# High and low parts for the gates, the branches and the output of a token mixer, with GpSimd adding the branches

## The diff under test

Gate pairs 4 to 11, the branches and the output projection now go through `high` and `low` as the experts' weights do: their 36 units come in pairs of 1 MB, are split by ScalarE and VectorE, and each float32 matmul becomes three float32r ones. Four slots of `high` are used for this up to the fourth unit of the output projection. The other operands are split as well: the normalised input (`lat_h`, `lat_l`), the three branch outputs (`yh`, `yw`) and each tile of `mix` (`mix_h`, `mix_l`). VectorE multiplies the branches with the gates, GpSimd does the two additions of each tile, ScalarE rounds the sum and VectorE takes the low part. The output projection no longer waits for all of `mix`; its first group waits for one tile after another. `forward(0)` moves ahead of the gate pair that stood before it, the other steps of Hyena and the splits are in another order, and GpSimd issues the loads of the sorting tables and of `x` after the branches instead of after `back(1)`. The diff leaves out renamed semaphores and the address of the weights.

```diff
@@ -82,7 +82,9 @@
 FIRST_HALF = ([("ada", c) for c in range(4)] + [("in", VALUES), ("in", KEYS), ("in", QUERIES), ("ada", 4),
               ("in", OUTGATE), ("ada", 5), ("in", FOURIER), ("in", HYENA), ("in", HYENA + 1), ("ada", 6),
               ("in", HYENA + 2)]
-              + [u for i in range(5) for u in (("ada", 7 + i), ("in", GATES + i))] + [("in", GATES + 5)])
+              + [("ada", 7), ("in", GATES), ("ada", 8), ("in", GATES + 1), ("ada", 9), ("ada", 10), ("ada", 11)])
+WHOLE_GATES, SPLIT_GATES = 4, 8
+PART = {"lat": 1, "y": {2: 2, 1: 3, 0: 4}, "mix": 5}
 CHUNK_OF = {u: n for n, u in enumerate(FIRST_HALF)}
 IN_ORDER = ([("v", i) for i in range(4)] + [("k", i) for i in range(4)] + [("q", 0), ("q", 1), ("o", 0), ("o", 1)]
             + [("f", 0), ("f", 1)] + [("h", i) for i in range(6)] + [("g", i) for i in range(12)])
...
@@ -127,8 +130,12 @@
     first = {}
     for n, u in enumerate(units):
         first.setdefault(u[0:2] if u[0] in ("qkv", "wo") else u[0], n)
-    split0 = first["expert"]
-    assert split0 % NRAW % 4 == 0 and len(units) % 2 == 0
+    split0, br0, wo0, split1 = CHUNK * len(FIRST_HALF), first["branch"], first["out"], first["expert"]
+    assert len(units) % 2 == 0
+
+    def slot_of(n):
+
+        return 2 + (n - split0) % 4 if n < wo0 + 4 else (n - split1 + 2) % NHIGH
 
     with ExitStack() as ctx:
         def sb(name, shape, dt=F32):
...
@@ -248,6 +254,12 @@
         yfr = ar[:, 12288:14336].rearrange("p (f c) -> p f c", f=4)
 
         mix = rh[:, 0:2048].rearrange("p (k t) -> p k t", k=KT)
+        lat_h, lat_l = alias("lat_h", [P, KT, T], ar_at, 9216), alias("lat_l", [P, KT, T], rh_at, 0)
+        y_of = (hyc[:, 8:12, :], zfn, osig)
+        yh = [alias(f"yh{b}", [P, BT, T], *((rs_at, 2560), (rh_at, 3072), (rh_at, 2048))[b]) for b in range(3)]
+        yw = [alias(f"yw{b}", [P, BT, T], ar_at, (8192, 14352, 15376)[b]) for b in range(3)]
+        mtmp = ar[:, 13312:14336].rearrange("p (b n t) -> p b n t", b=2, n=2)
+        mix_h, mix_l = alias("mix_h", [P, KT, T], ar_at, 11264), alias("mix_l", [P, KT, T], rh_at, 0)
         silu_g = ar[:, 8192:8704].rearrange("p (t c) -> p t c", t=TT)
         hidden = ar[:, 8704:9216].rearrange("p (t c) -> p t c", t=TT)
         route = ar[:, 9216:9376]
...
@@ -454,8 +459,14 @@
             gp.wait_ge(S("hy_energy"), 1)
             decays(1)
             gp.wait_ge(S("hy_back"), 2)
+            gp.dma_start(cxf[:, 0:1920], a["masks"]).then_inc(S("masks_landed"), 16)
+            for m in range(KT):
+                gp.wait_ge(S("gated"), m + 1)
+                gp.tensor_tensor(mix[:, m, :], mix[:, m, :], mtmp[:, m % 2, 0, :], ALU.add).then_inc(S("mixed"), 1)
+                gp.wait_ge(S("mixed"), 2 * m + 1)
+                gp.tensor_tensor(mix[:, m, :], mix[:, m, :], mtmp[:, m % 2, 1, :], ALU.add).then_inc(S("mixed"), 1)
+            gp.wait_ge(S("unit_used"), wo0 - split0)
             gp.dma_start(ar[:, 10496:10766], a["moe_tables"]).then_inc(S("sort_tables"), 16)
-            gp.dma_start(cxf[:, 0:1920], a["masks"]).then_inc(S("masks_landed"), 16)
             gp.dma_start(x, a["x"].rearrange("(t p) d -> p t d", p=P)).then_inc(S("x_landed"), 16)
             gp.wait_ge(S("masks_landed"), 16)
             gp.wait_ge(S("x_landed"), 16)
@@ -601,6 +612,23 @@
                 product(bank("k", i)[:, :], lambda k: w[:, i, k, :], lambda k: hc[:, :, k, :]).then_inc(S("in_done"), 1)
                 if i == 3:
                     used()
+
+            def weights(n):
+
+                pe.wait_ge(S("low_done"), n - split0 + 1)
+                return high[:, slot_of(n), :], low[:, n % NRAW, :]
+
+            def split_gates(i):
+
+                p = bank("g", i)
+                pe.wait_ge(S("part_split"), PART["lat"])
+                for m in range(2):
+                    w = weights(split0 + 2 * (i - WHOLE_GATES) + m)
+                    for k in range(KT):
+                        for l, r in ((0, 0), (1, 0), (0, 1)):
+                            last = mm(p[:, m * T:(m + 1) * T], w[l][:, k * P:(k + 1) * P], (lat_h, lat_l)[r][:, k, :],
+                                      k == 0 and (l, r) == (0, 0), k == KT - 1 and r == 1)
+                    last.then_inc(S("unit_used"), 1)
 
             def in_pair(kind, i):
 
...
@@ -834,55 +862,65 @@
             ada_on(8)
             in_pair("g", 3)
             energy_columns(1)
+            fold_columns(8, pm[1][:, 0:8])
             spectrum(1)
             turn_channels(0)
-            fold_columns(8, pm[1][:, 0:8])
-            in_pair("g", 4)
+            ada_on(9)
             forward(0)
-            ada_on(9)
-            in_pair("g", 5)
             fold_columns(9, pm[1][:, 0:8])
+            split_gates(4)
+            ada_on(10)
+            split_gates(5)
+            fold_wide(10)
             back(0)
-            in_pair("g", 6)
-            ada_on(10)
+            ada_on(11)
+            split_gates(6)
+            fold_wide(11)
             turn_channels(1)
-            in_pair("g", 7)
-            fold_wide(10)
+            split_gates(7)
             forward(1)
-            in_pair("g", 8)
-            ada_on(11)
-            in_pair("g", 9)
-            fold_wide(11)
+            split_gates(8)
+            split_gates(9)
             back(1)
-            in_pair("g", 10)
-            in_pair("g", 11)
+            split_gates(10)
+            split_gates(11)
 
             pe.wait_ge(S("in_out"), len(IN_ORDER))
             for m in range(KT):
                 if m >= 2:
-                    pe.wait_ge(S("mixed"), m - 1)
+                    pe.wait_ge(S("gated"), m - 1)
                 for i, b in enumerate((2, 1, 0)):
                     n = 3 * m + i
-                    if n % (2 * CHUNK) == 0:
-                        if n:
-                            used()
-                        w = use(br0 + n // (2 * CHUNK)).rearrange("p b (h k) c -> p (b h) k c", h=2)
-                    if (m, b) == (0, 0):
-                        pe.wait_ge(S("hy_z"), 2)
+                    w = weights(br0 + n // 2)
+                    if m == 0:
+                        pe.wait_ge(S("part_split"), PART["y"][b])
                     dst = pd[:, 2 * (m % 2) + b // 2, (b % 2) * T:(b % 2 + 1) * T]
-                    y = (hyc[:, 8:12, :], zfn, osig)[b]
-                    last = product(dst, lambda k: w[:, n % (2 * CHUNK), k, :], lambda k: y[:, k, :], nk=BT)
-                last.then_inc(S("branched"), 1)
-            used()
-
-            pe.wait_ge(S("mixed"), KT)
+                    for k in range(BT):
+                        c = (n % 2) * 512 + k * P
+                        for l, r in ((0, 0), (1, 0), (0, 1)):
+                            last = mm(dst, w[l][:, c:c + P], (yh, yw)[r][b][:, k, :],
+                                      k == 0 and (l, r) == (0, 0), k == BT - 1 and r == 1)
+                    if n % 2:
+                        last.then_inc(S("unit_used"), 1)
+                    elif i == 2:
+                        last.then_inc(S("mixer_done"), 1)
+
             for c in range(2):
-                await_chunk(pe, wo0 + c)
-                w = half_chunk(wo0 + c)
                 for t in range(TT):
-                    product(pd[:, 2 * t + c, :], lambda k: mix[:, k, t * P:(t + 1) * P], lambda k: w[:, k, :]
-                            ).then_inc(S("out_done"), 1)
-                used()
+                    if c == 0:
+                        pe.wait_ge(S("gated"), KT - 1 + t)
+                    for k in range(KT):
+                        if c == 0 and t == 0:
+                            pe.wait_ge(S("part_split"), PART["mix"] + k)
+                        w = weights(wo0 + 4 * c + k // 2)
+                        for l, r in ((0, 0), (0, 1), (1, 0)):
+                            last = mm(pd[:, 2 * t + c, :], (mix_h, mix_l)[l][:, k, t * P:(t + 1) * P],
+                                      w[r][:, (k % 2) * 512:(k % 2 + 1) * 512], k == 0 and (l, r) == (0, 0),
+                                      k == KT - 1 and l == 1)
+                        if t and k % 2:
+                            last.then_inc(S("unit_used"), 1)
+                    if t == 0:
+                        last.then_inc(S("mixer_done"), 1)
 
             turn(1, 0)
             turn(1, 1)
...
@@ -1329,9 +1362,11 @@
                 while at[0] <= min(n, len(units) - 1):
                     s = at[0]
                     await_unit(act, s)
-                    if s >= split0 + NHIGH:
+                    if s >= split1:
                         act.wait_ge(S("unit_used"), s - split0 - NHIGH + 1)
-                    nc.scalar.copy(high[:, (s - split0) % NHIGH, :], ring[:, s % NRAW, :]
+                    elif split0 + 4 <= s < wo0 + 4:
+                        act.wait_ge(S("unit_used"), s - split0 - 4 + 1)
+                    nc.scalar.copy(high[:, slot_of(s), :], ring[:, s % NRAW, :]
                                    ).then_inc(S("high_done"), 1)
                     at[0] += 1
 
...
```

(150 more changed lines are left out.)

## The program it belongs to

```python
def token_mixer_out(z, grid, lp, ml_out):
    y_hy = hyena_branch(z[..., :OFF_FN], grid, lp)      # 512 channels, two FFT convolutions
    y_fn = fnet_branch(z[..., OFF_FN:OFF_ML])           # 512 channels
    return merge_branches(y_hy, y_fn, ml_out, z[..., OFF_GATE:], lp)

def merge_branches(y_hy, y_fn, y_ml, gate_pre, lp):
    B, L, _ = gate_pre.shape
    dt = gate_pre.dtype                                 # float32
    ys = jnp.stack([y_hy, y_fn, y_ml], axis=2).astype(dt)
    proj = jnp.einsum("blkc,kcd->blkd", ys, lp["w_branch"])
    g = jax.nn.sigmoid(gate_pre.astype(jnp.float32)).reshape(B, L, N_BRANCH, D_MODEL).astype(dt)
    return jnp.sum(g * proj, axis=2) @ lp["w_out"]

# in first_block:
x = x + mod_l[2] * token_mixer_out(zl, lat_grid, lp, ml_l)
x = x + mod_l[5] * hier_moe(modulate(rmsnorm(x, norm2_w[l]), mod_l[3], mod_l[4]), lp)
```

## The kernel as it stood

| what | value |
|---|---|
| time, median of 3 runs | 2174.47 us (2171.69 to 2176.61) |
| profiled execution | 2172.44 us, span 2170.6 us |
| TensorE (PE) busy | 2035.8 us, 94% of the span |
| VectorE (DVE) busy | 1321.4 us, 61% |
| ScalarE (ACT) busy | 957.0 us, 44% |
| GpSimd (POOL) busy | 134.0 us, 6% |
| share of the chain that ended last | PE 84%, DVE 9%, ACT 4%, issue 1%, DMA 1% |
| DMA, mean | 170 GB/s |
| granted TensorE clock, 427.6 to 471.5 us | 1.00 |
| granted TensorE clock, 471.5 to 500.9 us | 0.94 |

### Profiler output for the unedited kernel

How to read it: one execution, slowest core, us unless ns; L and a number is a source line. 1 busy time by engine, 2 the same in 40 slices (tenths; PEclk the granted TensorE clock), 3 DMA queues, 4 the chain that set the end, 5 groups by cost and what they waited for, 6 DMA issues and landing times.

```text
span 2170.6 us, 27605 instructions
## 1 busy us (share of the span) xinstructions
PE 2035.8 (94%) x11200; PEld 1634.8 (75%) x11200; DVE 1321.4 (61%) x1929; ACT 957.0 (44%) x1524; POOL 134.0 (6%) x124
## 2 busy tenths in 40 slices
PE   6999899997999988999999998999898999979997
PEld 2468767775888676887999986888786888867886
DVE  3455832246888777555787785655776655857554
ACT  2223332014888355443454454544464544454442
POOL 1000000000000220000010112000011000220000
PEclk9999999998999999999999999999999999999999
DMA  8142453533899434554543332555433555424551
GB/s 350 55 155 88 160 181 134 203 124 133 320 345 344 165 109 154 177 191 162 187 159 135 139 134 106 195 184 184 165 138 127 195 182 187 172 78 175 177 192 58
DMA packets 48895, 370.06 MB, mean 170 GB/s; under 512 B 5579, under 2 KB 5750, under 8 KB 9921
## 3 DMA queue, kind: packets, MB, share of 16 engines
q1 hardware_dynamic: 43632, 349.20, 44.1%
q0 software_dynamic: 4848, 18.64, 2.5%
q10 hardware_dynamic: 288, 0.47, 0.1%
HBM read 367.23 MB, written 1.05 MB: 170 GB/s over the span
## 4 chain that ended last, share of the span: by engine, by line
PE 84%; DVE 9%; ACT 4%; issue 1%; DMA 1%; POOL 0%; SPq 0%; ACTq 0%; DVEq 0%
PE pg L483 53%; PE pd L483 25%; PE pm L483 3%; DVE small L2172 1%; DVE rs L2208 1%; DVE rs L2207 1%; DVE low L1860 1%; PE pm L1067 1%; DMA ring<-in_wstream 1%; PE pm L1207 1%; DVE rs L2168 1%; DVE ar L1964 1%; ACT high L1334 1%; ACT ar L1746 1%; DVE xs L2217 1%
## 5 line engine op out<-in xcount | busy, mean ns | idle before, releaser
L1860 DVE TENSOR_TENSOR low<-ring,high 128x1024 fp32r<-128x1024 f32 x536 | 651.5, 1242 | 298.0 <-ACT high L1334 297.3
L1334 ACT CAST high<-ring 128x1024 fp32r<-128x1024 f32 x536 | 547.6, 1049 | 302.6 <-PE pd L483 120.1
L483 PE MATMUL pg<-high,xs 128*128 128x512 f32 (+1 forms) x1984 | 574.6, 368 | 21.4 <-DVE xs L2217 13.2
L483 PEld LDWEIGHTS pg<-high,xs 128*128 128x128 f32 x1984 | 361.9, 192 | 86.6 <-issue 19.6
L483 PE MATMUL pg<-low,xs 128*128 128x512 f32 (+1 forms) x992 | 362.6, 365 | 0.0
L483 PE MATMUL pd<-high,hid 128*128 128x512 f32 x864 | 282.3, 396 | 5.6 <-DVE hid L2338 5.6
L483 PE MATMUL pg<-xs,high 128*128 128x256 f32 x1344 | 242.2, 283 | 0.0
L483 PEld LDWEIGHTS pg<-low,xs 128*128 128x128 f32 x992 | 190.9, 192 | 29.4
L483 PEld LDWEIGHTS pg<-xs,high 128*128 128x128 f32 x1344 | 206.2, 188 | 5.3 <-issue 5.3
L483 PE MATMUL pg<-rh,ring 128*128 128x256 f32 (+1 forms) x832 | 203.9, 404 | 0.0
L483 PEld LDWEIGHTS pd<-high,hid 128*128 128x128 f32 x864 | 162.5, 188 | 44.9 <-DVE hid L2338 6.6
(11 more groups left out here) (366 smaller groups left out, 2190.2 us busy)
## 6 DMA issues: line engine op xcount, KB each, us to landing
ring<-in_wstream SPq DMA_DIRECT2D x208, 1024.0 KB, 4.8
ring<-in_wstream SPq DMA_DIRECT2D x31, 2048.0 KB, 7.8
ring<-in_experts SPq DMA_DIRECT2D x60, 1024.0 KB, 4.9
gb<-in_long_rows POOLq DMA_DIRECT2D x21, 512.0 KB, 4.8
hdec<-in_hy_decay POOLq DMA_DIRECT2D x4, 512.0 KB, 6.7
rh<-in_xt SPq DMA_DIRECT2D x1, 1024.0 KB, 11.7
rh<-in_ctx SPq DMA_DIRECT2D x1, 1024.0 KB, 19.7
cx<-in_cx_tables POOLq DMA_DIRECT2D x1, 1024.0 KB, 5.1
```

What stands on the lines that cost most here:

```text
L483: ins = nc.tensor.matmul(dst, lhs, rhs, start=start, stop=stop, skip_group_check=skip)
L1334: nc.scalar.copy(high[:, (s - split0) % NHIGH, :], ring[:, s % NRAW, :]).then_inc(S("high_done"), 1)
L1860: V.tensor_tensor(low[:, s % NRAW, :], ring[:, s % NRAW, :], high[:, (s - split0) % NHIGH, :].bitcast(F32), ALU.subtract).then_inc(S("low_ ...
```

## Forecast, written ahead of the run

The prediction took TensorE to bound the changed stretch: cheaper gate, branch and output-projection products plus shorter waits save about 25 us, 6 to 7 us are given back, 18 to 19 us stay, giving 2156 us, range 2149 to 2165 us.

## Measured

The kernel needs nearly the same time, 0.4% less.

The changed kernel takes 2167.88 us (median of 9 runs, 2163.73 to 2171.57) against 2175.99 us before (9 runs, 2171.69 to 2179.73). The ratio is 0.996, with a 95% interval of 0.995 to 0.997: about 8 us less, where 18.5 us less were forecast, and outside the range of 2149 to 2165 us. The profiled execution took 2164.03 us, with a span of 2162.0 us.

The account below looks back on a forecast made before the run.

Parts of the forecast that it names:

- That TensorE set the time before, with hardly a gap: In the changed stretch TensorE's matmuls follow almost without a gap; gate pair 6.91 us, branches 41.72 us, output projection 29.43 us.
- mostly under TensorE's work: 36 added splits of 1.24 us on VectorE, 45 us of work, would mostly be hidden, exposed in two places.
- The price of the products: float32r products cost 0.229 us (512 columns) or 0.123 us (256); branches give 6.3 us, output projection 7.4 us.
- The gates and Hyena's new order: Eight gate pairs at 5.90 us give 8.1 us; Hyena steps without their gate pair and first splits may cost 2 us.
- The wait in the output projection: At the projection's start, TensorE waits about 4 us for VectorE to split the third unit of w_out.
- GpSimd's additions: Two additions for the last mix tile, 1.34 us each, stand before VectorE's split of the third w_out unit.
- The strongest way to the other side: VectorE's queue starves TensorE 1.5 to 2 us per gate pair and mix tile, ending near 2182 us; slower had chance 0.03.

## Review

### Why the prediction was wrong

**The cause of the miss is a ring between the queues of VectorE, GpSimd and ScalarE in the mix loop; it costs 10.8 us.** VectorE multiplies tile m with the gates only after the low parts of the next weights; these need ScalarE's high copies; the high copies stand in ScalarE's queue behind the rounding of tile m-1; and that waits for GpSimd's two additions of tile m-1. One turn takes 5.86 us, and TensorE needs 4.35 us for a tile. The branch stretch, from the first branch product to the end of the wait in the output projection, took 43.81 us before and 51.24 us after. The forecast was about 42.2 us: 35.4 us of branches, 2.8 us for the projection's first twelve products and 4 us of waiting. With ScalarE's high copies of the next weights put ahead of that rounding, and nothing else changed, it took 40.42 us and the kernel 2155.5 us, 0.9912 of before; without that it is 2167.88 us, 0.996 of before.

**That TensorE set the time before, with hardly a gap: right.** The stretch of 192 records over 41.72 us shows it. The step that failed is the one drawn from it, that 36 splits and the other new work would lie "mostly under TensorE's work". As busy time each engine does have room: for a tile GpSimd's two additions take 1.6 us, and VectorE's one or two low parts (1.23 us each), three multiplications and low part of the mix take about 3.3 us on average, both less than TensorE's 4.35 us. But the forecast didn't follow one tile through the queues, where these steps stand one behind the other, and ScalarE's 36 high copies, 1.05 us each, stood in no term of it.

**The price of the products: right for 256 columns, too low for the output projection.** A gate pair went from 6.91 us to 5.76 to 5.92 us (forecast 5.90). The branches, once they could run freely, took 34.78 us for 288 products, 0.121 us each (forecast 35.4). The output projection's 96 products of 512 columns took about 24.1 us (84 of them 21.31 us) where 22.0 us were forecast, so it gave 5.3 us and not 7.4 us. The price of 0.229 us was taken from a stretch at full clock, and here the granted clock was 0.57 from 472 to 476 us: the first nine products behind the wait came 0.43 us apart, the others 0.23 us. The reordered kernel has the same: 0.60 behind the wait, and 21.30 us for the 84. The Trainium skill, page "FP8 and Floating Point Precision", section "TensorE Precision Notes", says that true float32 makes four passes through the array and the reduced form reads float32 and truncates it. The trace agrees on the direction: three products of 256 columns take 0.36 us, and one float32 matmul of 256 columns 0.43 us (41.72 us for 96).

**The gates and Hyena's new order: nearly right.** Eight pairs were to give 8.1 us less 2 us of exposed waits, and the wait of 0.85 us before the branches was to go, 7 us in all; the branches start 6.85 us earlier. That wait, though, stayed at 0.93 us, so the rest did a little better than forecast.

**The wait in the output projection: right in place and nearly in size.** Forecast about 4 us for the third unit of `w_out`; TensorE waited 3.7 us for its low part, and 2.8 us with ScalarE's order changed. In the changed kernel the ring added a wait of 2.1 us for the second unit.

**GpSimd's additions: mis-sized, and on the safe side.** Forecast 1.34 us each, measured 0.85 and 0.73 us. Shorter additions did not save the loop, since the fault is the order. With the additions on VectorE (0.44 us each) the ring still turned in 5.07 us, and the kernel took 2162.39 us.

**The strongest way to the other side named a danger close to the real one.** It was a VectorE queue in which splits stand behind the mix, with GpSimd's additions slower than 1.34 us, at 1.5 to 2 us a tile, also for the gates. The mix tiles did lose 1.5 us each (5.86 - 4.35), but with faster additions and through ScalarE's queue, which it did not name; that the size agrees is luck. The gates did not lose it, so it brought back part of the gain and not all of it.

**Not foreseen: 2.3 us between the output projection and the experts.** The stretch went from 37.36 to 39.66 us. I first took two low parts on the chain for it; moving them away left 39.63 us, as the products beside them ended no earlier. There the granted clock was 0.65 in a window of 6 us where it had been 1.00, and in the run with the low parts moved 0.51, with products of 512 columns 0.43 us apart instead of 0.23. What made the clock fall there was not isolated.

**The sum.** Of the 18.5 us forecast, the branch stretch lost 9.0 us (51.24 against 42.2), the output projection's products 2.1 us and the stretch behind them 2.3 us. That leaves 5.1 us, and layer 0 starts 5.25 us earlier in the profiled executions. The time fell by 8.1 us; the other 3 us or so lie in unchanged code and within its spread. That 18.5 less the ring's 10.8 us comes near 8.1 us is therefore partly chance, and so is the 2155.5 us of the reordered kernel, so near to the forecast of 2156: its branch stretch is 1.8 us shorter than forecast, while the projection and the stretch behind it are longer.

### What to carry to other kernels

When work for several engines is interleaved by tile, a sum of busy time for each engine is not enough: follow one tile from queue to queue and ask, at each wait, what stands behind it that doesn't need it. Here a weight copy with all its inputs ready stood behind a wait for another engine's sum, and the order of one queue was worth 10.8 us, more than the 8.1 us that the whole change had brought. In a profile such a ring shows as a chain in which the same few short rows of several engines repeat at a fixed period, while the engine that should be the limit is missing; an engine's timeline then names the wait in front of the work that was ready.

### What the runs showed of the hardware that was not expected

GpSimd and VectorE slow each other. With ScalarE's order changed, VectorE's low parts fall on GpSimd's additions, and both grow. GpSimd's timeline of that kernel, in the last tile but one and the last:

```profile
454.13 0.85 POOL L465 TENSOR_TENSOR rh<-rh,ar 128x256 f32<-128x256 f32 x1 [2.16 <-DVE ar L2242]
455.05 1.60 POOL L467 TENSOR_TENSOR rh<-rh,ar 128x256 f32<-128x256 f32 x1
...
459.06 0.73 POOL L467 TENSOR_TENSOR rh<-rh,ar 128x256 f32<-128x256 f32 x1
```

VectorE's, over the same time:

```profile
454.30 1.76 DVE L1916 TENSOR_TENSOR low<-ring,high 128x1024 fp32r<-128x1024 f32 x1
461.20 1.23 DVE L1916 TENSOR_TENSOR low<-ring,high 128x1024 fp32r<-128x1024 f32 x1 [0.52 <-ACT high L1369]
```

Where they overlap, the second addition takes 1.60 us and the low part 1.76 us; alone they take 0.73 and 1.23 us. The Trainium skill, page "SBUF — State Buffer", section "Who interferes with whom", states that a VectorE instruction with two SBUF inputs contends with a GpSimd instruction that reads SBUF. Both instructions here are of that kind, and the numbers agree that they contend: both take longer. In that kernel it costs nothing, as TensorE sets the pace, but little room is left: VectorE waits for TensorE 0.8 to 0.9 us in every two tiles. In the kernel after the ring kept the two apart, and no low part in the mix loop took more than 1.23 us.

TensorE's clock can be low in a stretch in which its products follow one another: it was granted 0.65 and 0.51 of full speed in windows in which PE was busy for 5.99 and 6.00 of 6 us (the kernel after, and the run with the earlier low parts). Spacings of 0.43 and 0.23 us for the same product fit the levels of 1.2 and 2.4 GHz. The Trainium skill, page "TensorE: Matmul & The Clock Gate", Part 1, gives these two as the states of the clock that one will see, and the spacings agree. The fall does not begin in these products. It shows already in the 20 small matmuls for the slots' shares, which stand before them: in both kernels they took 3.4 us behind a wait of 1.3 us, against 2.4 us in the kernel before behind a wait of 1.0 us. What brought the clock down was not tried.
